# A two-layer encoder trunk with experts: low halves and masks made on VectorE, three slots for split weights, last units done block by block, and first-round rows gathered raw

## The edit

Two dense units' low halves and the mask additions move from GpSimd to VectorE. Split dense weights get third homes in memory that is free at the time, and both engines split further ahead at several places. The first projection is cut into three parts instead of four. The last two units of each output projection are multiplied block by block (both units for the first token block, then both for the second), and activations are turned per half block. In the routed layer the first round picks rows of the residual stream itself, scaled by the matrix that picks them, and the gain is applied when the halves are made; the normalised rows for later rounds are made after the first round's operands. One of the small counting products of the router moves to another bank. The diff, cut to its core:

```diff
...
 SPLIT = 3
 SPLIT_D = 2
 FFS = FF // 256
-U_LAT = 4
+LAT_PARTS = (2, 2, 4)
+U_LAT = len(LAT_PARTS)
 U_OUT0 = U_LAT + 2
 U_EVEN = U_OUT0 + 4
 PRM_FIRST = 4 * KD + POOL_G + 2 + 1
...
 U_ODD0 = U_EVEN + U_FFN
+HOME_E, HOME_M, HOME_O = 2, 3, 4
+def homes():
+    out = [u % 2 for u in range(U_OUT0)] + [1, 0, HOME_E, 1]
+    for i in range(U_ODD0 + 8 - U_EVEN):
+        out.append((0, HOME_E if i < 6 else HOME_M, 1)[i % 3])
+    return out + [1, 0, 1, 0, HOME_O, 1]
+HOME = homes()
+assert len(HOME) == U_DENSE
+def freed_by(u):
+    before = [v for v in range(u) if HOME[v] == HOME[u]]
+    return before[-1] + 1 if before else 0
...
         dw_lo = at("dw_lo", [P, SPLIT_D, UNIT], A_RING + SPLIT_D * UNIT, F32R)
+        spare_hi = [at("dw_hi_e", [P, UNIT], A_E + 3264, F32R), at("dw_hi_m", [P, UNIT], A_MIX, F32R), at("dw_hi_o", [P, UNIT], A_E, F32R)]
+        spare_lo = [at("dw_lo_e", [P, UNIT], A_E + 5312, F32R), at("dw_lo_m", [P, UNIT], A_MIX + 2048, F32R), at("dw_lo_o", [P, UNIT], A_E + 2048, F32R)]
...
         w_in0, w_in1 = t["ev_w_in"], t["od_w_in"]
-        for part in range(U_LAT):
-            dense_units.append(rows_of(w_in0, part * 256, 2, A_W, A_W + LAT))
+        for part, nk in enumerate(LAT_PARTS):
+            dense_units.append(rows_of(w_in0, sum(LAT_PARTS[:part]) * P, nk, A_W, A_W + LAT))
         for c in range(2):
...
             return raw_in[slot], 16 * (before + (unit - U_DENSE) // RAW_E + 1) + 16 * (U_EXP // RAW_E) * rnd
+        def hi_of(unit, w):
+            return (dw_hi[:, HOME[unit], 0:w] if HOME[unit] < HOME_E else spare_hi[HOME[unit] - HOME_E][:, 0:w])
+        def lo_of(unit, w):
...
                     sp.dma_start(bias0[:, :, :], t["bias0"]).then_inc(bias_in, 16)
                     sp.dma_start(bias1[:, :, :], t["bias1"]).then_inc(bias_in, 16)
+                    sp.wait_ge(multiplied, U_EVEN + 5)
...
-            def low_half_of(unit):
-                pool.wait_ge(lo_ready, unit)
-                pool.wait_ge(hi_ready, unit + 1)
-                if unit < U_DENSE:
-                    w, lo, hi = unit_width(unit), dw_lo[:, unit % SPLIT_D, :], dw_hi[:, unit % SPLIT_D, :]
-                else:
-                    w, lo, hi = UNIT, wlo[:, unit - U_DENSE, :], whi[:, unit - U_DENSE, :]
-                pool.tensor_tensor(lo[:, 0:w], raw_of(unit)[:, 0:w], hi[:, 0:w].bitcast(F32), ALU.subtract).then_inc(lo_ready, 1)
-            low_half_of(U_EVEN)
-            pool.wait_ge(bias_in, 32)
-            pool.tensor_tensor(bias0[:, :, :], bias0[:, :, :], C("mask0").unsqueeze(1).broadcast_to([P, HEADS, P]), ALU.add).then_inc(bias_ready, 1)
-            pool.tensor_tensor(bias1[:, :, :], bias1[:, :, :], C("mask1").unsqueeze(1).broadcast_to([P, HEADS, SEQ]), ALU.add).then_inc(bias_ready, 1)
-            low_half_of(U_ODD0)
             pool.wait_ge(x_ready, 8)
             pool.wait_ge(multiplied, U_ODD0)
...
-            for c in range(TC):
-                pool.wait_ge(hg_ready, 2 * c + 2)
-                pool.dma_start(h_rows[c * P:(c + 1) * P, :], xn[:, c, :]).then_inc(h_saved, 16)
...
                 fold_into(info_f[:, 1 + j:2 + j], fold[:, 0:1, :])
             chain(pool.tensor_scalar(slot_of[:, NE:NE + MORE, :], slot_of[:, NE:NE + MORE, :], -float(P), None, ALU.add))
             pool.tensor_copy(info[:, 1:], info_f[:, 1:]).then_inc(later_ready, 1)
+            for c in range(TC):
+                pool.wait_ge(hg_ready, 2 * c + 2)
+                pool.dma_start(h_rows[c * P:(c + 1) * P, :], xn[:, c, :]).then_inc(h_saved, 16)
...
                     last = mm(bank[:, c * P:(c + 1) * P], C("ones"), diag[:, c, :], start=True, stop=True)
                 last.then_inc(row_made, 1)
-            def tokens_major(layer, banks, width, nk, turn=False):
-                for part in range(KD // nk):
+            def tokens_major(layer, banks, width, parts, turn=False):
+                for part, nk in enumerate(parts):
                     w = take(nk, width)
                     for c in range(TC):
                         for k in range(nk):
...
-            def back_to_width(n, units, chunk_of, following=None):
+            def back_to_width(n, chunk_of):
                 w = take(2, D)
-                ins = to_width(w, 0, chunk_of, n == 0, n == units - 1)
-                if n == units - 1:
-                    ins.then_inc(c0_done, 1)
-                to_width(w, 1, chunk_of, n == 0, n == units - 1, following).then_inc(multiplied, 1)
+                for c in range(TC):
+                    ins = to_width(w, c, chunk_of, n == 0, False)
+                ins.then_inc(multiplied, 1)
+            def last_two(chunk_a, chunk_b, following, b_ready):
+                wa = take(2, D)
+                to_width(wa, 0, chunk_a, False, False)
+                pe.wait_ge(*b_ready)
+                wb = take(2, D)
+                to_width(wb, 0, chunk_b, False, True).then_inc(c0_done, 1)
+                to_width(wa, 1, chunk_a, False, False, following).then_inc(multiplied, 1)
+                to_width(wb, 1, chunk_b, False, True).then_inc(multiplied, 1)
             def scores(c, q_of, k_of):
...
+            def hidden(b):
+                return lambda k, c: [v[:, b, k * SEQ + c * P:k * SEQ + (c + 1) * P] for v in (hid_hi, hid_lo)]
...
                         spread_rstd(1, B[7])
-                if step:
+                if 0 < step < FFS - 1:
                     pe.wait_ge(hid_ready, step)
-                    b = (step - 1) % 2
-                    back_to_width(step - 1, FFS, lambda k, c: [v[:, b, k * SEQ + c * P:k * SEQ + (c + 1) * P] for v in (hid_hi, hid_lo)],
-                                  2 if step == FFS else None)
-            tokens_major(2, (B[0], B[1]), 512, 4, True)
-            tokens_major(2, (B[2], B[3]), 512, 4)
+                    back_to_width(step - 1, hidden((step - 1) % 2))
+            pe.wait_ge(hid_ready, FFS - 1)
+            last_two(hidden(FFS % 2), hidden((FFS - 1) % 2), 2, (hid_ready, FFS))
+            tokens_major(2, (B[0], B[1]), 512, (4, 4), True)
+            tokens_major(2, (B[2], B[3]), 512, (4, 4))
             features_major(2, B[4])
             spread_rstd(2, B[7])
...
                 pe.wait_ge(place_pick, 2)
-                pe.wait_ge(hg_ready, 4)
                 for b in range(2):
                     for k in range(4 * b, 4 * b + 4):
                         for c in range(TC):
-                            last = mm(B[4 + b][:, (k % 4) * P:(k % 4 + 1) * P], xn[:, c, k * P:(k + 1) * P], pick[:, c, :], start=(c == 0), stop=(c == TC - 1))
+                            last = mm(B[4 + b][:, (k % 4) * P:(k % 4 + 1) * P], x[:, c, k * P:(k + 1) * P], pick[:, c, :], start=(c == 0), stop=(c == TC - 1))
                     last.then_inc(turned_ready, 1)
...
                     act.wait_ge(s, v)
-                    if SPLIT_D <= u < U_DENSE:
-                        act.wait_ge(multiplied, u - SPLIT_D + 1)
+                    if u < U_DENSE and freed_by(u):
+                        act.wait_ge(multiplied, freed_by(u))
                     if u >= U_DENSE:
                         act.wait_ge(multiplied, U_DENSE)
                         A(whi[:, u - U_DENSE, :], raw_of(u), ACT.Copy).then_inc(hi_ready, 1)
                         continue
                     w = unit_width(u)
-                    A(dw_hi[:, u % SPLIT_D, 0:w], raw[:, u % RAW, 0:w], ACT.Copy).then_inc(hi_ready, 1)
+                    A(hi_of(u, w), raw[:, u % RAW, 0:w], ACT.Copy).then_inc(hi_ready, 1)
...
                 gained(layer, gain, 0)
+                split_to(ahead)
                 gained(layer, gain, 1)
-                split_to(ahead)
                 load_table(ACT.Sqrt)
                 square(layer, 0)
...
                 A(silu0[:, step % 2, :], silu0[:, step % 2, :], ACT.Silu).then_inc(silu_ready, 1)
-                split_to(gate + 3 if step else gate + 2)
+                split_to(gate + 3)
                 act.wait_ge(hid_made, step + 1)
                 A(hid_hi[:, step % 2, :], hid0[:, step % 2, :], ACT.Copy).then_inc(hid_hi_ready, 1)
             split_to(U_ODD0)
...
             for c in range(TC):
-                act.wait_ge(xT_done, 2 * (3 * TC + c) + 1)
-                for k in range(4):
-                    A(hT[:, k, c * P:(c + 1) * P], turned(3, c, k), ACT.Copy, scale=PR("g_ffn1")[:, k:k + 1]).then_inc(hT_act, 1)
-                square(3, c)
+                if c:
+                    square(3, 1)
+                for b in range(c, 2):
+                    act.wait_ge(xT_done, 2 * (3 * TC + c) + b + 1)
+                    for k in range(4 * b, 4 * b + 4):
+                        A(hT[:, k, c * P:(c + 1) * P], turned(3, c, k), ACT.Copy, scale=PR("g_ffn1")[:, k:k + 1]).then_inc(hT_act, 1)
+                if c == 0:
+                    square(3, 0)
             root(3)
...
-            packed_out(0)
+            for b in range(2):
+                act.wait_ge(turned_ready, b + 1)
+                for k in range(4 * b, 4 * b + 4):
```

(122 more changed lines are left out.)

5 lines of the change are left out of this document (1 added, 4 removed).

## The program it belongs to

```python
D_MODEL, SEQ, DEPTH, D_FF, N_EXPERTS, TOP_K, EXPERT_FF = 1024, 256, 2, 2816, 8, 2, 3584

def reference(x, ...):
    cos, sin = rope_tables(SEQ)
    # layer 0: pooling mixer and latent attention side by side, then a dense SwiGLU
    h = rms_norm(x, ev_norm_mix)
    x = x + even_mixer(h, ev_w_in, ..., ev_w_out, cos, sin)
    h = rms_norm(x, ev_norm_ffn)
    x = x + (silu(h @ ev_ffn_w_gate) * (h @ ev_ffn_w_up)) @ ev_ffn_w_down
    # layer 1: chunked attention with a relative bias and a spatial-gating MLP side by side, then experts
    h = rms_norm(x, od_norm_mix)
    x = x + odd_mixer(h, od_w_in, od_rel_bias, od_sgu_..., od_w_out)
    h = rms_norm(x, od_norm_ffn)
    x = x + moe_swiglu(h, od_router, od_moe_w_gate, od_moe_w_up, od_moe_w_down)
    return rms_norm(x, final_norm)

def moe_swiglu(h, router, w_gate, w_up, w_down):
    t = h.reshape(b * s, d)
    top_val, top_idx = lax.top_k(t @ router, TOP_K)
    top_w = softmax(top_val)
    gates = sum(one_hot(top_idx, N_EXPERTS) * top_w[..., None], axis=1)
    out = zeros((b * s, d))
    for e in range(N_EXPERTS):
        out = out + gates[:, e:e + 1] * swiglu(t, w_gate[e], w_up[e], w_down[e])
    return out.reshape(b, s, d)
```

## Where the time went without the edit

| quantity | value |
|---|---|
| median of 3 runs | 1395.69 us (1394.81 to 1397.91) |
| profiled execution, its own time | 1400.87 us |
| its span | 1399.0 us |
| mean granted clock of TensorE | 0.983 |
| TensorE busy | 1350.0 us (96%) |
| VectorE busy | 1096.3 us (78%) |
| ScalarE busy | 915.4 us (65%) |
| GpSimd busy | 101.8 us (7%) |
| HBM read | 422.34 MB, 308 GB/s with writes over the span |

### Its profile

One profiled execution on the slowest core, in us unless ns is written; L12 is line 12 of the kernel. 1 busy time (PEld: TensorE's weight loads), 2 busy tenths in 40 slices (PEclk: granted clock), 3 DMA queues, 4 the chain that ended last, 5 costly groups with the idle time before them and its releaser, 6 DMA issues.

```text
span 1399.0 us, 18576 instructions
## 1 busy us (share of the span) xinstructions
PE 1350.0 (96%) x6834; PEld 1143.6 (82%) x6834; DVE 1096.3 (78%) x851; ACT 915.4 (65%) x783; POOL 101.8 (7%) x99
## 2 busy tenths in 40 slices
PE   7889999999987999999999999999999999999997
PEld 6679899978876888888888888888888888888886
DVE  4735655556648888988898898888888889888897
ACT  6435333455554777777777777777777777777775
POOL 0210200010105300000000000000000000001000
PEclk9989999999988999999999999999999999999999
DMA  9324655545067999999999999999999999999992
GB/s 353 113 82 132 246 181 181 183 160 172 29 226 284 381 387 369 386 367 390 372 381 387 360 391 383 375 378 376 386 369 381 383 373 386 369 395 377 395 394 99
DMA packets 194490, 431.33 MB, mean 308 GB/s; under 512 B 7056, under 2 KB 38928, under 8 KB 194320
## 3 DMA queue, kind: packets, MB, share of 16 engines
q1 hardware_dynamic: 190880, 417.65, 81.6%
q0 software_dynamic: 3568, 13.11, 2.4%
HBM read 422.34 MB, written 8.39 MB: 308 GB/s over the span
## 4 chain that ended last, share of the span: by engine, by line
PE 91%; DVE 5%; ACT 2%; issue 1%; DMA 0%; POOL 0%; SPq 0%; DVEq 0%; ACTq 0%
PE bank L633 29%; PE bank L635 28%; PE bank L634 28%; PE bank L962 2%; DVE dw_lo L1265 1%; PE bank L728 1%; ACT dw_hi L1023 1%; DVE hT_lo L1295 1%; PE bank L781 0%; DVE wlo L1262 0%; ACT hT_hi L1045 0%; DMA x<-in_x 0%; ACT S L1074 0%; PE bank L905 0%; PE bank L872 0%
## 5 line engine op out<-in xcount | busy, mean ns | idle before, releaser
L1624 DVE TENSOR_TENSOR wlo<-raw,whi 128x2048 fp32r<-128x2048 f32 x286 | 653.2, 2291 | 97.1 <-ACT whi L1210 96.0
L1210 ACT ACTIVATE whi<-raw 128x2048 fp32r<-128x2048 f32 x286 | 547.8, 1918 | 148.0 <-PE bank L635 148.0
L633 PE MATMUL bank<-whi,xe_hi 128*128 128x512 f32 x896 | 355.1, 396 | 3.4 <-DVE xe_lo L1582 3.4
L635 PE MATMUL bank<-whi,xe_lo 128*128 128x512 f32 x896 | 350.2, 391 | 0.0
L634 PE MATMUL bank<-wlo,xe_hi 128*128 128x512 f32 x896 | 349.4, 390 | 0.0
L1265 DVE TENSOR_TENSOR dw_lo<-raw,dw_hi 128x2048 fp32r<-128x2048 f32 (+1 forms) x55 | 124.9, 2272 | 101.7 <-ACT dw_hi L1023 101.7
L633 PEld LDWEIGHTS bank<-whi,xe_hi 128*128 128x128 f32 x896 | 168.7, 188 | 39.8 <-DVE xe_lo L1582 3.5
L635 PEld LDWEIGHTS bank<-whi,xe_lo 128*128 128x128 f32 x896 | 168.5, 188 | 36.0
L634 PEld LDWEIGHTS bank<-wlo,xe_hi 128*128 128x128 f32 x896 | 168.9, 188 | 33.5
L633 PE MATMUL bank<-whi,ht_hi 128*128 128x512 f32 x448 | 176.7, 394 | 0.3 <-DVE wlo L1624 0.3
L635 PE MATMUL bank<-whi,ht_lo 128*128 128x512 f32 x448 | 174.6, 390 | 0.0
(11 more groups left out here) (265 smaller groups left out, 1312.4 us busy)
## 6 DMA issues: line engine op xcount, KB each, us to landing
raw<-in_od_moe_w_up SPq DMA_DIRECT2D x104, 1024.0 KB, 7.9
raw<-in_od_moe_w_down SPq DMA_DIRECT2D x96, 1024.0 KB, 7.5
raw<-in_od_moe_w_gate SPq DMA_DIRECT2D x88, 1024.0 KB, 7.7
raw_more<-in_od_moe_w_gate SPq DMA_DIRECT2D x24, 1024.0 KB, 7.6
raw_more<-in_od_moe_w_down SPq DMA_DIRECT2D x16, 1024.0 KB, 7.6
raw<-in_ev_ffn_w_gate SPq DMA_DIRECT2D x11, 1024.0 KB, 5.4
raw<-in_ev_ffn_w_up SPq DMA_DIRECT2D x11, 1024.0 KB, 5.4
raw<-in_ev_ffn_w_down SPq DMA_DIRECT2D x11, 1024.0 KB, 5.0
```

What stands on the lines that cost most here:

```text
L633: mm(out, a[0], b[0], start=first, stop=False)
L635: return mm(out, a[1], b[0], start=False, stop=last)
L1210: A(whi[:, n % SPLIT, :], raw_of(U_DENSE + n), ACT.Copy).then_inc(hi_ready, 1)
L1624: V.tensor_tensor(wlo[:, n % SPLIT, :], raw_of(U_DENSE + n), whi[:, n % SPLIT, :].bitcast(F32), ALU.subtract).then_inc(lo_ready, 1)
```

## Timing with the edit

Faster: a run takes 0.67% less time than it did.

The changed kernel took 1387.25 us (median of 14 runs, 1383.93 to 1392.68), the kernel before 1397.53 us beside it (14 runs, 1393.47 to 1401.90). The ratio is 0.9933, with a 95% interval of 0.9923 to 0.9943: faster by 0.67%, about 10 us. The forecast was 1376 us, about 20 us less. A few executions far above the others (1442.41 us in the run with the masks on GpSimd, 1686.26 us in the one with the last units in their old order, 7658 us twice of the kernel before) are in no ratio of this document.

The account below looks back on a forecast made before the run. TensorE was taken to set the time from the first expert on, so savings lay in its waits in the first 430 us: 17.5 us, plus 2 to 3 of clock, giving about 1376 us, range 1366 to 1388.

Parts of the forecast that it names:

- sum of removed waits: In the first 430 us, where TensorE waits for operands: 2 + 6 + 3 + 2.5 + 4 = 17.5 us saved.
- clock term: From 420 to 455 us, at a granted clock of 0.82: shorter idle time may give back 2 to 3 us more.
- Ahead of the latent rows: A low half of 2.20 us ahead of the latent rows TensorE waits for goes behind them: 2 us.
- The residual junctions: After each output projection, the second block's residual no longer waits behind the first's low halves: about 2 at three junctions, 6 us.
- The long low half: The 6.30 us low half coincides with GpSimd's mask additions; on VectorE at steps 8 and 9 these find slack: 3 us.
- The odd layer's start: The 2.30 us low half there moves earlier through the third slot: 2 to 3 us, 2.5 in the sum.
- The start of the experts: Ahead of the first expert, normalised rows leave the path and one weight low half goes behind gathered rows: 5 less 1, 4 us.
- way to lose: At the first expert VectorE falls behind, TensorE starves, the clock stays low: about 1400 us; slower by over 0.2% had chance 0.04.

## Review

### Why the prediction was wrong

The direction was right and the size was twice too large. The forecast was 17.5 us of removed waits and 2.5 us of clock, 1376 us in all; the kernel went from 1397.53 to 1387.25 us. The step that failed is the sum of removed waits. It took each operation that was moved off TensorE's path as a wait removed, and counted nothing for the waits that the moved operations bring at the next place: TensorE waited less by 6.0 us (49.0 to 43.0 us; 41.4 in a second trace), not by 17.5.

The main cause of what was measured is these shorter waits, by themselves about 4 of the 10 us, together with TensorE at full clock for longer, about 6 us. The split is read from runs with about the same clock, 0.986 to 0.988: the changed kernel took 1390.5 to 1392.7 us in three of them, the kernel before 1395.1 to 1398.0. The typical granted clock went from about 0.985 in the runs before to 0.991 in those after, which is an estimated 0.006 x 1390 = 8 us of clock time, part of it during waits, where it costs nothing. So the prediction's clock term of 2.5 us was too small, which hid part of the miss in the waits: that 1387.25 us still lies just within the stated range (1366 to 1388 us) is owed to the clock and to luck, not to the sum. One place ties the two together: in the kernel before, TensorE fell to half clock behind a wait of 2.64 us at 164 us, and in all eight later traces both the wait and the stretch at half clock are gone. Elsewhere the stretches differ from run to run: two traces of the changed kernel, 7.8 us apart, have the matmuls busy for 1338.9 and 1348.3 us.

- **Ahead of the latent rows: forecast 2 us, got nothing.** Moving a low half behind the latent rows cut TensorE's wait for them from 2.89 to 0.97 us, but two low halves (5.92 us) then stood between those rows and the values on VectorE, and TensorE waited 2.17 us for the values instead. The step that failed is to count a moved operation as hidden without reading what the engine owes next. Ahead of that, the first projection cut into three parts instead of four had no term in the sum. TensorE's waits for its low halves were 2.86 us in three pieces (0.37, 2.02 and 0.47) and are 3.91 us (0.41, 0.74 and 2.76). No run undoes this cut alone.
- **The residual junctions: forecast 6 us, got about 1.5 us of waits.** The low halves of the first block did come under products, as forecast. TensorE's wait for the second block fell from 2.29 to 0.78 us at the first junction and from 1.21 to 0.87 us at the third; at the second a wait of 0.51 us went and one of 0.89 us came. Yet with the last two units put back unit by unit the kernel took 1393.61 us, ratio 0.9957 to the kernel before (0.9936 to 0.9977), where the changed kernel had 0.9933 (0.9923 to 0.9943) and 0.9916 (0.9899 to 0.9934): 3 to 6 us slower, of which TensorE's waits explain about 1.5. These ratios come from runs at different times; the changed kernel with GpSimd's sums started earlier, run beside that one, took 1388.21 us. So the order is one of the larger parts of the gain, mostly by the clock, for which the sum had 2 to 3 us in all.
- **The long low half: forecast 3 us, got 4.0 us of waits for another reason.** Its stretch (6.30 us beside GpSimd's mask additions) was read rightly. TensorE's waits between 110 and 280 us fell from 2.64 and 1.71 us to 0.32 us. But with the mask additions alone back on GpSimd they stay at 0.3 us, although a VectorE operation of 0.7 us then takes 5.13 us, and the kernel takes 1389.37 us; with two slots (units in the old order) and the masks on VectorE they stay at 0.3 us too. So neither the move of the masks nor the third slot is needed for it beside the rest of the change; both undone together was not run, so one may stand in for the other. The shorter of the two waits ended, at 127.67 us, just as VectorE finished a low half (at 127.56), and the change lets both engines split one unit further ahead at that step; no run undoes this alone.
- **The odd layer's start: forecast 2.5 us, got nothing.** The wait was 1.92 us and is 1.96. The prediction took the slot for the limit, but with two slots the wait is 1.95 us. (At three other places two slots cost 3.1 us of waits in the trace, though nothing in the median: 1393.10 against 1393.61 us, both with the last units in their old order.) What the timeline shows in its place is ScalarE's order, which no run changed: the high half stands behind two table loads and the squares, and VectorE starts the low half (304.05 us) when it is made:

```profile
296.44 1.28 ACT L1057 ACT_TABLE_LOAD   x1
...
297.97 1.06 ACT L1079 ACTIVATE xn<-x 128x1024 f32<-128x1024 f32 x1
...
300.57 1.28 ACT L1057 ACT_TABLE_LOAD   x1
301.87 0.20 ACT L1057 ACTIVATE warm<-warm 128x1 f32<-128x1 f32 x1
302.10 3.71 ACT L1052 ACTIVATE dw_hi<-raw 128x2048 fp32r<-128x2048 f32 x2
```

- **The start of the experts: forecast 4 us, got 5.6 and gave 4.35 back.** The waits for the picks and the gathered low halves fell from 7.3 to 1.65 us. Then TensorE waited 1.71 and 2.64 us inside the first expert, where it had waited 0.3. The prediction named a VectorE that falls behind there as its way to lose, for the right stretch; the 1.71 us are that. For the 2.64 us the reason is GpSimd, for which the prediction had no term: the experts start 22.2 us earlier in this pair of traces and GpSimd's chain of sums for the later rounds only 13.2 us earlier (423.0 against 436.24 us), and the chain takes 30.3 us instead of 26.7, as its operations of 0.20 us take 2.1 to 2.3 us beside VectorE's low halves. It ended 28.6 us after the first expert product and ends 41.0 us after it now, where VectorE wants it 37 to 38 us after that product. With VectorE's wait for the chain moved six units later, the kernel took 1393.58 us: the chain took 40.3 us instead of 30.3, and a 6.9 us wait for the first row store took the place of the first one. With the chain started 6.3 us earlier it ended 1.8 us earlier, and the kernel took 1388.21 us. With the whole routed start undone it took 1389.90 us, beside 1386.84 us for the changed kernel. By the medians this part of the change is worth about 3 us, after what it gives back, but the intervals (0.9926 to 0.9962 and 0.9899 to 0.9934) overlap.

On the stretched sums the Trainium skill's page "SBUF — State Buffer", section "SBUF: two separate sides", states that a VectorE operation with two inputs in SBUF and a GpSimd operation that reads SBUF exclude each other for the whole of the instruction that starts first. This case's traces agree: sums of 0.20 us take 2.12 to 2.35 us beside low halves of 2.28 us. One sum, whose record starts 0.44 us before three low halves in a row, took 7.18 us, as long as all three.

What stays open is how the clock's part divides between the parts of the change, as single runs of one kernel differ by up to 10.1 us (1383.93 to 1392.68 us for the changed kernel, 1380.67 to 1390.75 us with the chain started earlier).

### What to carry to other kernels

A sum of removed waits holds only if each engine's next duty is read too: an operation moved behind one consumer stands ahead of the next one, and a serial chain on a side engine does not move forward with the stage that asks for it. Before counting on another buffer, look in the timeline at what the engine that fills it does just then; where its own order holds it up, the buffer brings nothing (1.96 us of wait with three slots, 1.95 with two). Where TensorE's clock differs from run to run, compare medians of many runs, or runs with the same mean clock, and each trace's busy time at given work, and not one pair of spans.

### What was not expected of the hardware

- A GpSimd sum of 2 values per partition took 7.18 us beside three low halves in a row on VectorE, and 0.19 us alone. The other way round, a VectorE operation of 0.7 us took 5.13 us beside a GpSimd addition of 6.70 us.
- Removing a wait of VectorE made the kernel 6.7 us slower: while VectorE stood idle, GpSimd's sums ran at 0.20 us each, and without that the chain took 40.3 us instead of 30.3.
- TensorE's clock fell to half at different places in two traces of one kernel whose dense waits agree to 0.2 us but for one at the start, and the busy time of the same 6834 matmuls differed by 9.4 us.
